# Eight of the 31 depthwise-conv taps computed on VectorE, with the layer norm's sums added up there

## The diff under test

In the conv's products the first 4 of the 16 steps of each group are left out (8 taps, two to a step), and the tap matrices shrink by a quarter. VectorE computes these 8 taps as a chain of 8 operations on 128x260 values in ACC; for the tiles from 1 on, the chain begins with the negative mean of the first tile, so that the separate subtraction falls away but for tile 0. VectorE alone now empties the conv bank, with four operations of 64x130 that add the bias and ACC. The first 162 columns of GLU are now multiplied by the mask on their own. The conv rows and their squares are added up over the tiles 0 to 6 on VectorE, and TensorE takes two sums and the last tile's row and square where it took 16 products.

```diff
+DVE_STEPS = 4
+DVE_TAPS = PHASES * DVE_STEPS
-TAPW = STEPS * P
+TAPW = (STEPS - DVE_STEPS) * P
...
# ScalarE
-            def even_columns(m):
-                act.wait_ge(s_cpe, 2 * m + 2)
-                for g in range(2):
-                    own = slice(g * HALF, (g + 1) * HALF)
-                    last = F_(CONV[own, m, 0:LAST - HIST:2], PS[0:HALF, 6, g * ROWS_OUT:(g + 1) * ROWS_OUT], ACT.Identity,
-                              bias=PAR[own, PBDW + m:PBDW + m + 1])
-                last.then_inc(s_even, 1)
...
             for m in range(KT):
-                if m >= 2:
-                    even_columns(m - 2)
                 if m >= 1:
                     split_hi(U_PW1 + m + AHEAD)
...
# VectorE
+            def taps_of(m):
+                for k in range(DVE_TAPS):
+                    src, tap = GLU[:, m, k:k + LAST - HIST], par(PTAP + m * CW + k)
+                    if k >= 1:
+                        dve.wait_ge(s_acc, taps_done[0])
+                    if k == 0 and m == 0:
+                        v.tensor_scalar(ACC[:, :], src, tap, None, ALU.mult).then_inc(s_acc, 1)
+                    else:
+                        v.scalar_tensor_tensor(ACC[:, :], src, tap, ACC[:, :] if k else M0[:, 0:LAST - HIST],
+                                               ALU.mult, ALU.add).then_inc(s_acc, 1)
+                    taps_done[0] += 1
+            def take_conv(m):
                 v.scalar_tensor_tensor(CONV[:, m, LAST - HIST:N0], GLU[:, m, LAST:NX], par(PTAP + m * CW + HIST),
                                        TAIL[:, m, :], ALU.mult, ALU.add)
                 dve.wait_ge(s_cpe, 2 * m + 2)
+                dve.wait_ge(s_acc, taps_done[0])
                 for g in range(2):
                     rows = slice(g * HALF, (g + 1) * HALF)
-                    last = v.tensor_scalar(CONV[rows, m, 1:LAST - HIST:2], PS[HALF:P, 6, g * ROWS_OUT:(g + 1) * ROWS_OUT],
-                                           PAR[rows, PBDW + m:PBDW + m + 1], None, ALU.add)
-                last.then_inc(s_odd, 1)
+                    for b in range(PHASES):
+                        last = v.scalar_tensor_tensor(CONV[rows, m, b:LAST - HIST:2],
+                                                      PS[b * HALF:(b + 1) * HALF, 6, g * ROWS_OUT:(g + 1) * ROWS_OUT],
+                                                      PAR[rows, PBDW + m:PBDW + m + 1], ACC[rows, b:LAST - HIST:2], ALU.add, ALU.add)
+                last.then_inc(s_conv, 1)
+            def first_mean_taken():
+                dve.wait_ge(s_mean, 1)
+                v.tensor_scalar(M0[:, :], PS[:, 7, 0:N0], -1.0, None, ALU.mult).then_inc(s_m0, 1)
...
+            def add_conv(m):
+                dve.wait_ge(*shifted(m))
...
+                v.tensor_tensor(SUMC[:, :], SUMC[:, :] if m > 1 else CONV[:, 0, :], CONV[:, m, :], ALU.add).then_inc(s_sumc, 1)
+            def add_square_of(m):
+                dve.wait_ge(*square_made(KT + m))
...
+                v.tensor_tensor(SUMQ[:, :], SUMQ[:, :] if m > 1 else square_at(KT, N0), square_at(KT + m, N0), ALU.add).then_inc(s_sqd, 1)
             for m in range(KT):
                 if m >= 2:
-                    odd_columns(m - 2)
+                    take_conv(m - 2)
+                if m >= 3:
+                    add_conv(m - 2)
+                if m >= 4:
+                    add_square_of(m - 3)
...
+                v.tensor_tensor(GLU[:, m, 0:HALO], GLU[:, m, 0:HALO], MASK[:, 0:HALO], ALU.mult).then_inc(s_glu, 1)
                 dve.wait_ge(s_glu, m + 1)
                 phases(m)
-                if 2 <= m:
-                    shift(m - 2)
-            odd_columns(KT - 2)
-            shift(KT - 2)
+                if m == 2:
+                    first_mean_taken()
+                if m >= 1:
+                    taps_of(m - 1)
+            take_conv(KT - 2)
+            add_conv(KT - 2)
+            add_square_of(KT - 3)
...
+            taps_of(KT - 1)
+            add_square_of(KT - 2)
+            take_conv(KT - 1)
...
# TensorE
             def conv(m):
                 if m >= 1:
-                    pe.wait_ge(s_even, m)
-                    pe.wait_ge(s_odd, m)
+                    pe.wait_ge(s_conv, m)
...
-                    for j in range(STEPS):
+                    for j in range(DVE_STEPS, STEPS):
...
-            def add_shifted(m):
-                pe.wait_ge(s_d, m + 1)
-                mm(PS[:, 7, 0:N0], MEAN, CONV[:, m, :], start=m == 0, stop=m == KT - 1)
-                add_square(KT + m, N0, 5)
+            def add_sums():
+                pe.wait_ge(s_m0, 1)
+                pe.wait_ge(s_sumc, KT - 2)
+                mm(PS[:, 7, 0:N0], MEAN, SUMC[:, :], start=True, stop=False)
+                pe.wait_ge(s_sqd, KT - 2)
+                mm(PS[:, 5, 0:N0], MEAN, SUMQ[:, :], start=True, stop=False).then_inc(s_sum, 1)
+                pe.wait_ge(s_conv, KT)
+                mm(PS[:, 7, 0:N0], MEAN, CONV[:, KT - 1, :], start=False, stop=True)
+                add_square(2 * KT - 1, N0, 5)
...
                 if m >= 1:
                     conv(m - 1)
-                if m >= 3:
-                    add_shifted(m - 3)
-            add_shifted(KT - 3)
             conv(KT - 1)
-            for m in range(KT - 2, KT):
-                add_shifted(m)
+            add_sums()
```

More of the change, by code:

```diff
@@ L145 @@
 ROOTS = (0, "layer norm", 1, 2, 3, 4)
-POOLED = 2 * KT
-SUMS_AT = [KT * i if i < 2 else POOLED + 2 * (i - 2) for i in range(len(ROOTS) + 1)]
+SUMS_AT = [0] + [KT + 2 * i for i in range(len(ROOTS))]
 def build(nc, a):
@@ L190, in build @@
             TAIL = sb("TAIL", [P, KT, NX - LAST], F32, s)
+            ACC = sb("ACC", [P, LAST - HIST], F32, s)
+            SUMC = sb("SUMC", [P, N0], F32, s)
+            SUMQ = sb("SUMQ", [P, N0], F32, s)
             RSTD = sb("RSTD", [P, N0], F32, s)
@@ L300, in square_used @@
             norm, m = divmod(n, KT)
-            if n < POOLED:
+            if norm == 0:
                 return s_sum, n + 1
+            if norm == 1 and m < KT - 1:
+                return s_sqd, max(m, 1)
             if m == KT - 1:
@@ L305, in square_used, with shifted @@
             return s_sqa, (norm - 2) * (KT - 2) + max(m, 1)
+        def shifted(m):
+            return (s_d, 1) if m == 0 else (s_conv, m + 1)
         def bank(t, n):
@@ L374, in build @@
         s_lop = sem("weight_lo_ready_from_pool")
-        s_even = sem("even_conv_columns_taken")
-        s_odd = sem("odd_conv_columns_taken")
+        s_acc = sem("conv_dve_tap_added")
+        s_conv = sem("conv_taken")
+        s_sumc = sem("conv_added_up")
+        s_sqd = sem("square_added_by_dve")
         s_mean = sem("first_tile_mean_ready")
@@ L569, in _ @@
                 split_hi(u)
-            def even_columns(m):
-                act.wait_ge(s_cpe, 2 * m + 2)
-                for g in range(2):
-                    own = slice(g * HALF, (g + 1) * HALF)
-                    last = F_(CONV[own, m, 0:LAST - HIST:2], PS[0:HALF, 6, g * ROWS_OUT:(g + 1) * ROWS_OUT], ACT.Identity,
-                              bias=PAR[own, PBDW + m:PBDW + m + 1])
-                last.then_inc(s_even, 1)
             def shifted_square(m):
-                act.wait_ge(s_d, m + 1)
+                act.wait_ge(*shifted(m))
                 square(KT + m, CONV[:, m, :])
@@ L597, in _ @@
                     shifted_square(m - 2)
-            even_columns(KT - 2)
             shifted_square(KT - 2)
             table(ACT.Sqrt)
-            even_columns(KT - 1)
             shifted_square(KT - 1)
@@ L822, in phases @@
                     last.then_inc(s_xp, 1)
-            def odd_columns(m):
+            taps_done = [0]
+            def taps_of(m):
[10 more added lines that the diff above has]
+            def take_conv(m):
                 v.scalar_tensor_tensor(CONV[:, m, LAST - HIST:N0], GLU[:, m, LAST:NX], par(PTAP + m * CW + HIST),
@@ new lines, in take_conv @@
+                last.then_inc(s_conv, 1)
+            def first_mean_taken():
+                dve.wait_ge(s_mean, 1)
+                v.tensor_scalar(M0[:, :], PS[:, 7, 0:N0], -1.0, None, ALU.mult).then_inc(s_m0, 1)
+                dve.wait_ge(s_m0, 1)
+                v.tensor_tensor(CONV[:, 0, :], CONV[:, 0, :], M0[:, :], ALU.add).then_inc(s_d, 1)
+                v.tensor_tensor(TAIL[:, 1:KT, :], TAIL[:, 1:KT, :],
+                                M0[:, LAST - HIST:N0].unsqueeze(1).broadcast_to((P, KT - 1, NX - LAST)), ALU.add).then_inc(s_m0, 1)
+                dve.wait_ge(s_m0, 2)
@@ new lines, in add_conv @@
+            def add_conv(m):
+                dve.wait_ge(*shifted(m))
+                if m == 1:
+                    dve.wait_ge(s_d, 1)
+                else:
+                    dve.wait_ge(s_sumc, m - 1)
+                v.tensor_tensor(SUMC[:, :], SUMC[:, :] if m > 1 else CONV[:, 0, :], CONV[:, m, :], ALU.add).then_inc(s_sumc, 1)
+            def add_square_of(m):
+                dve.wait_ge(*square_made(KT + m))
+                if m > 1:
```

(43 more changed lines are left out.)

## What the kernel has to compute

```python
CONV_WIDTH = 31
def _conv_module(h, hist, w_pw1, b_pw1, w_dw, b_dw, ln_g, ln_b, w_pw2, b_pw2):
    a = h @ w_pw1 + b_pw1
    glu = a[..., :D_MODEL] * jax.nn.sigmoid(a[..., D_MODEL:])
    full = jnp.concatenate([hist, glu], axis=1)          # hist is zero for the prompt
    c = jax.nn.silu(_layernorm(_causal_dwconv(full, w_dw, b_dw), ln_g, ln_b))
    return c @ w_pw2 + b_pw2, full[:, -(CONV_WIDTH - 1):]

def _layernorm(x, g, b):
    mu = jnp.mean(x, axis=-1, keepdims=True)
    var = jnp.mean(jnp.square(x - mu), axis=-1, keepdims=True)
    return (x - mu) * lax.rsqrt(var + EPS) * g + b
```

## Baseline

| | us |
|---|---|
| median of 3 timed runs | 569.12 (568.34 to 569.38) |
| the profiled execution | 567.6, span 565.8 |
| its PE, DVE, ACT, POOL busy | 539.1, 354.9, 301.1, 209.2 |
| one channel tile of the conv module, 88.00 to 102.60 | 14.60 |
| in it: PE, DVE, ACT, POOL busy | 14.60, 3.97, 3.71, 4.73 |
| last gate tile of the conv module taken (VectorE, L854) | starts at 120.46 |
| mean of the layer norm taken (VectorE, L870) | starts at 139.06 |

### Its profile

The page is one execution under the profiler, slowest core; times in us unless marked ns, Lnnn a source line. Parts: engine busy times, 40 slices in busy tenths (PEclk is TensorE's granted clock), DMA queues, the critical chain, the costliest instruction groups (busy, mean ns, idle before and its releaser), DMA issues.

```text
span 565.8 us, 11643 instructions; the slowest of 8 cores (563.2 to 565.8 us)
## 1 busy us (share of the span) xinstructions
PE 539.1 (95%) x4418; PEld 479.4 (85%) x4418; DVE 354.9 (63%) x722; ACT 301.1 (53%) x615; POOL 209.2 (37%) x271
## 2 busy tenths in 40 slices
PE   6899999999599999999999999999999999999894
PEld 3689999998488888888888888889878999999793
DVE  2873222223977788666667277445875888888653
ACT  4632222223456787766666265250385877678662
POOL 2263333301712366444445011022231344544695
PEclk8799999999799999999999999999999999999899
DMA  8987776666037566454575525237650899999941
GB/s 179 301 301 236 236 215 206 211 215 200 24 126 116 200 224 224 166 208 150 196 253 214 204 105 218 79 85 236 201 99 2 254 328 342 341 319 305 343 164 38
DMA packets 20464, 114.08 MB, mean 202 GB/s; under 512 B 4434, under 2 KB 6994, under 8 KB 7994
## 3 DMA queue, kind: packets, MB, share of 16 engines
q1 hardware_dynamic: 20410, 113.35, 63.0%
HBM read 111.89 MB, written 1.46 MB: 200 GB/s over the span
## 4 chain that ended last, share of the span: by engine, by line
PE 80%; DVE 8%; DMA 3%; issue 3%; POOL 3%; ACT 1%; SPq 0%; DVEq 0%; ACTq 0%; POOLq 0%
PE PS L1291 17%; PE PS L1289 16%; PE PS L1290 16%; PE PS L1358 10%; PE PS L1323 6%; PE PS L1303 3%; PE PS L1471 2%; POOL LO L1168 2%; PE PS L1308 2%; DMA RAW<-in_w_dn 2%; PE PS L1557 2%; PE PS L1341 2%; DMA X<-in_x 2%; DVE LO L758 1%; PE PS L1506 1%
## 5 line engine op out<-in xcount | busy, mean ns | idle before, releaser
L1289 PE MATMUL PS<-HP,HI 128*128 128x262 f32 (+2 forms) x504 | 189.3, 376 | 0.0
L1291 PE MATMUL PS<-HB,LO 128*128 128x262 bf16 (+2 forms) x504 | 145.8, 289 | 0.0
L1290 PE MATMUL PS<-HP,HI 128*128 128x262 f32 (+2 forms) x504 | 144.1, 286 | 0.0
L758 DVE TENSOR_TENSOR LO<-RAW,HI 128x1024 bf16<-128x1024 f32 (+1 forms) x97 | 130.1, 1350 | 21.2 <-ACT HI L530 20.9
L530 ACT ACTIVATE HI<-RAW 128x1024 fp32r<-128x1024 f32 (+1 forms) x117 | 129.6, 1129 | 16.2 <-PE PS L1291 11.6
L1289 PEld LDWEIGHTS PS<-HP,HI 128*128 128x128 f32 x504 | 101.1, 201 | 0.3
L1290 PEld LDWEIGHTS PS<-HP,HI 128*128 128x128 f32 x504 | 95.8, 190 | 0.3
L1168 POOL TENSOR_TENSOR LO<-RAW,HI 128x1024 bf16<-128x1024 f32 (+1 forms) x22 | 58.1, 2657 | 59.0 <-ACT HI L530 59.0
L1291 PEld LDWEIGHTS PS<-HB,LO 128*128 128x128 bf16 x504 | 48.3, 96 | 28.8
L1289 PE MATMUL PS<-MIDH,HI 128*128 128x262 f32 x176 | 64.5, 367 | 0.2 <-issue 0.2
L1202 POOL TENSOR_TENSOR SL<-SL,RS 128x262 f32<-128x262 f32 (+1 forms) x44 | 42.1, 957 | 48.6 <-ACT SL L645 48.6
(11 more groups left out here) (186 smaller groups left out, 997.9 us busy)
## 6 DMA issues: line engine op xcount, KB each, us to landing
RAW<-in_w_in SPq DMA_DIRECT2D x39, 1024.0 KB, 6.6
RAW<-in_w_dn SPq DMA_DIRECT2D x15, 1408.0 KB, 8.6
TAPS<-in_w_taps SPq DMA_DIRECT2D x16, 1024.0 KB, 7.5
RAW<-in_w_pw SPq DMA_DIRECT2D x11, 1024.0 KB, 10.6
XRAW<-in_w_in SPq DMA_DIRECT2D x5, 1024.0 KB, 7.7
RAW<-in_w_q SPq DMA_DIRECT2D x4, 1024.0 KB, 7.6
RAW<-in_w_o SPq DMA_DIRECT2D x3, 1024.0 KB, 6.2
RAW<-in_w_kv SPq DMA_DIRECT2D x2, 1024.0 KB, 6.1
```

Of the source, the lines that this page charges most:

```text
L758: v.tensor_tensor(LO[:, u % PARTS, lo:hi], raw_unit(u)[:, lo:hi], HI[:, u % PARTS, lo:hi].bitcast(F32), ALU.subtract).then_inc(s_lo, 1)
L1289: mm(out, HI[:, u % PARTS, w], hi[:, k, c:], start=k == 0, stop=False)
L1290: mm(out, HI[:, u % PARTS, w], lo[:, k, c:], start=False, stop=False)
L1291: last = mm(out, LO[:, u % PARTS, w], bf[:, k, c:], start=False, stop=k == kt - 1)
```

## Measured

Slower: a run takes 0.57% more time than it did.

The changed kernel takes 571.81 us (median of 4 runs, 571.64 to 572.61) against 568.91 us for the kernel before (median of 4 runs as well): a ratio of 1.0057 with a 95% interval of 1.0041 to 1.0073, so it is slower by 0.6%. The profiled execution took 572.61 us; its slowest core has a span of 570.8 us.

A forecast was written before the change was run, and what follows sets the result against it. TensorE bounded the conv module before; afterwards VectorE, held by GpSimd, would in four or five tiles. Losing 4 to 6 us at the start and regaining some 6 late, the mean comes about 2 us later: 571 us, between 560 and 577.

The forecast's parts named there:

- The main cause: Conv module: VectorE's XP writes and taps stand still during GpSimd's 4.8 us, making VectorE's round about 14.8 us.
- The rival: Conv module, from a follow-up: VectorE simply has too much tap work; low parts moved there give 578 to 586 us; no chance given.
- The sizes of the round: Per conv tile: TensorE needs 12 us; VectorE about 10 us, or about 14.8 us with GpSimd's work.
- The start: Start of the conv module: first mean must wait for tile 0's taps, costing some 4 to 6 us.
- where GpSimd's work falls: Conv tiles: the weight split right after the sigmoid moves GpSimd's 4.8 us from VectorE's idle time onto XP writes and taps.
- The missed term: Last conv (conv 7): the forecast had about 3.5 us of waiting for tile 6's taps and no slower clock.
- the 6 us that it gave back over the last two tiles: Last two conv tiles, free of GpSimd's work: some 6 us come back, though conv 7 waits about 3.5 us.
- 0.2 us in each of four or five tiles: Conv tiles with GpSimd's work: VectorE's round becomes about 14.8 us, where a tile took 14.6 us.
- the 2 us that it states: End of the conv module: the layer norm's mean is taken about 2 us later than at 139.06.
- The strongest case for the other side: Conv tiles: GpSimd's work falls into VectorE's waits or yields; 12 us tiles, 14 us saved, 555 us; faster had chance 0.32.

## Looking back

### Why the prediction was right, and which of its terms missed

The forecast was 571 us and slower; measured were 571.81 us, a ratio of 1.0057 (1.0041 to 1.0073) to the kernel before.

**The main cause: VectorE stands still while GpSimd makes the low weight parts, and VectorE now sets the pace.** The forecast took this from two places of the trace before, where a 0.525 us operation of VectorE took 1.28 us and a 0.3 us write 2.3 us, each ending just after an operation of GpSimd ended. In the changed kernel two of the four XP writes (VectorE's copies of the gated rows into the conv's layout), or two of the taps, take about 2.5 us in each tile in which GpSimd works, so that VectorE's round is 14.5 us where it is 10.3 us in a tile without GpSimd's work (on one core, the reads of the value tiles at 97.83 and 112.28 us, and at 112.28 and 122.59 us). With GpSimd's part cut to 16 columns and all else kept, the changed kernel took 554.58 us, 0.9764 of the kernel before; the same cut in the kernel before gave 0.9999. So the standing still costs the changed kernel some 16.6 us (1.0057 less 0.9764 of 568 us), and cost the kernel before nothing, since VectorE was then busy for only 4 of the 14.6 us of a tile. Without it the change would have been a gain of 2.4%.

The Trainium skill, "SBUF — State Buffer", section "Who interferes with whom", states that "A DVE instruction with two SBUF inputs contends with a GpSimd instruction that reads SBUF", and calls the port pair that the two share "an exclusive lock". By that rule the XP writes, the taps and the additions are held, and reads of PSUM are not; the traces agree: a write of 0.3 us took 2.4 us behind GpSimd, while VectorE's read of a dense tile, with one operand in PSUM, took its usual 0.46 us in the midst of GpSimd's 4.9 us (seen in the kernel whose weight split was held back until the conv bank was empty).

**The rival, that the mere amount of VectorE's work decides, is ruled out.** With GpSimd's low parts given to VectorE, 2.35 us more work in a tile, the kernel took 560.56 us (0.9867) and the round 12.5 us. With half of the taps back on TensorE it took 563.93 us (0.9931), so TensorE's work did not set the changed kernel's tiles either.

**The sizes of the round were right.** TensorE's need was put at 12 us and measured 11.9; VectorE's round at about 10 us, measured 10.3; with GpSimd 14.8 us, measured 14.5.

**The start: the right size for the wrong reason.** The forecast took 4 to 6 us as lost at the start, because the mean of the first tile must wait for the taps of tile 0. The loss was 4 to 5.5 us on the two cores that the stretches were taken from, but it is GpSimd's work again: on the slower of them the first conv waited 4.63 us for XP writes that GpSimd held back, and the product for the mean waited 0.82 us. With GpSimd's low parts cut to 16 columns and the taps and the mean as they were, the stretch from the first to the third gate tile took 15.45 us, less than the 16.9 us of the kernel before. So the size was luck.

**That the time depends on where GpSimd's work falls was right, but it was the smaller half.** The forecast said that ScalarE, freed of the conv bank, splits the weight right after the sigmoid and so brings GpSimd onto the writes and taps. With the split held back until the bank is empty the kernel took 565.81 us (0.9962): this gives 5.4 of the 16.6 us back. The other 11 stay: GpSimd's work then met the making of the gated rows (0.75 us longer) and their mask (2.0 us longer).

**The missed term: the clock in the last conv.** The forecast had TensorE wait about 3.5 us for the taps ahead of the last conv (measured 3.8), and it had no slower clock behind that wait in the 6 us that it gave back over the last two tiles. The granted clock fell to 0.50 behind the wait, the lower of the two levels, 1.2 GHz, and the last conv took 8.15 us instead of 5.5. Over the two tiles the gain was about 2 us on that core: 3.5 us in the first (11.05 us instead of 14.6) less 1.5 in the second (20.1 us from the last gate tile to the layer norm's mean, before 18.6). With eight products without use put into the wait the last conv took 5.63 us, that last stretch 17.5 us, and the kernel 569.83 us, 1.0033 of the kernel before. With 17.5 us the two tiles would have given 4.6 us; what the other 1.4 of the 6 us were stays open. The Trainium skill, "TensorE: Matmul & The Clock Gate", section "What's actually happening", says that "the default state is throttled, and activity releases the throttle"; by that rule a wait can cost more than its length, and here the trace agrees, 3.8 us of waiting and 2.6 us of slow conv.

**The total was closer than its terms.** The forecast's terms are 4 to 6 us lost at the start, 0.2 us in each of four or five tiles, and 6 us back. They add up to between 1.2 us earlier and 1 us later at the layer norm's mean, or to 2.3 to 4.5 us later if the 3.5 us wait still has to be taken off the 6; neither is the 2 us that it states. On the slowest core the mean came 4.7 us later: 0.6 before the first gate tile, 5.5 at the start, 0.7 in the four full tiles with GpSimd's work, 3.5 back in the next and 1.5 lost in the last. The medians lie 2.9 us apart, so the 571 us owes something to luck.

**The strongest case for the other side**, tiles of 12 us and 555 us in all, supposed that GpSimd's work falls into VectorE's waits or yields to it. When that work was cut, 554.58 us came: the right figure for a condition that the kernel does not meet.

### What to carry to other kernels

Before work goes to VectorE because it has idle time, add up VectorE's round with GpSimd's operations as waits in it, where both read SBUF: a short operation of VectorE met in the trace at 2 to 8 times its usual length is the sign, and it is enough that it stands there twice. A shared wait that costs nothing while an engine has slack is paid in full once that engine sets the pace; moving the blocking work to the engine that it blocks can then be the faster way, as it was here by 1.9%. And a wait of some 4 us put in front of a block of matmuls is to be priced with the slower clock behind it.

### What the runs showed of the hardware that was not expected

A chain of short VectorE operations does not keep GpSimd out: of two queued GpSimd operations the second was on its way after a single VectorE operation had run (one XP write or one tap took 2.3 to 2.5 us behind the first and the next one as long behind the second), though VectorE's operations follow each other within 0.03 us. Ahead of the last conv every unfilled wait of 3.8 to 4.9 us was followed by a slow conv (48 records in 7.0 to 8.6 us instead of 5.5, on all eight cores of the four kernels with eight taps on VectorE and no products put into the wait). In the changed kernel, in the one with the low parts on VectorE and in the one with the weight split held back, 3 us just behind that wait had a granted clock of 0.50 (cores 6, 0 and 0). With four taps on VectorE the wait was 1.55 us, and the last conv took its usual 6.5 us on every core. Ahead of earlier convs waits of 1.9 to 2.4 us did both: one conv behind a wait of 2.07 us took 7.28 us, another behind 2.27 us on the same core 5.63 us.

What a slow conv costs depends on what sets the tile. In the tiles with GpSimd's work VectorE set the round, and a slow conv there lengthened it by at most 0.25 us in the changed kernel. In the first tile without GpSimd's work TensorE set it: on the two cores whose conv was slow there, behind waits of 2.3 us, that tile took 12.6 and 12.7 us, on the other six 11.05.
